# Slots and gates kept in SBUF, and eight gather buffers in the last stage of a mixture-of-experts layer

### What does this kernel compute?

```python
logits = xt @ router_w + router_b
top_vals, top_idx = lax.top_k(logits, 4)
gates = jax.nn.softmax(top_vals, axis=-1)
# ... the rows of each expert go through its SwiGLU ...
out = out.reshape(cap, D) * slot_weight[:, None]
y = zeros((T + 1, D)).at[slot_token].add(out)[:T]
h = h + y
return h * rsqrt(mean(h * h, axis=-1) + 1e-5) * final_norm_g      # 1024 x 1024, float32
```

### What was edited?

The gates get an SBUF tensor that lives, as `slots_i` already does, until the last stage, and the last stage takes both from there; the stores to DRAM and the loads from it are gone, with their waits. The last stage's gather buffers (`yg`) and `h2` buffers (`hr`) grow from two tiles to eight, with a semaphore for each tile, so that GpSimd issues all 32 gathers without a wait. The load of `h2` for tile t+2 waits until that of tile t has landed, and stands in SyncE's order ahead of the store of tile t.

```diff
 def stage_route(...):
-        gate = sb("r_gate", [P, OT, TOP])
...
-        @block.sync
-        def _(sp):
-            sp.wait_ge(s_gate, 1)
-            sp.dma_start(scr["gate"].rearrange("(t p) c -> p t c", p=P), gate[:, :, :]).then_inc(s_st, 16)
-            sp.wait_ge(s_slot, 1)
-            sp.dma_start(scr["slot"].rearrange("(t p) c -> p t c", p=P), slots_i[:, :, :]).then_inc(s_st, 16)
-            sp.wait_ge(s_st, 32)
...
-def stage_combine(nc, io, out, scr):
+def stage_combine(nc, io, out, scr, slot, gate):
...
-        slot = sb("c_slot", [P, OT, TOP], U32)
-        gate = sb("c_gate", [P, OT, TOP])
-        yg = sb("c_yg", [P, 2, TOP, D])
-        hr = sb("c_hr", [P, 2, D])
+        yg = sb("c_yg", [P, OT, TOP, D])
+        hr = sb("c_hr", [P, OT, D])
...
         @block.sync
         def _(sp):
             sp.dma_start(g_bc[:, :], io["final_norm_g"].partition_broadcast(P)).then_inc(s_in, 16)
-            sp.dma_start(slot[:, :, :], scr["slot"].rearrange("(t p) c -> p t c", p=P)).then_inc(s_in, 16)
-            sp.dma_start(gate[:, :, :], scr["gate"].rearrange("(t p) c -> p t c", p=P)).then_inc(s_in, 16)
-            sp.dma_start(hr[:, 0, :], scr["h2"][0:P, :]).then_inc(s_h[0], 16)
+            for t in range(2):
+                sp.dma_start(hr[:, t, :], scr["h2"][t * P:(t + 1) * P, :]).then_inc(s_h[t], 16)
             for t in range(OT):
-                if t + 1 < OT:
-                    if t >= 1:
-                        sp.wait_ge(s_res, t)
-                    sp.dma_start(hr[:, (t + 1) % 2, :],
-                                 scr["h2"][(t + 1) * P:(t + 2) * P, :]).then_inc(s_h[(t + 1) % 2], 16)
+                if t + 2 < OT:
+                    sp.wait_ge(s_h[t], 16)
+                    sp.dma_start(hr[:, t + 2, :],
+                                 scr["h2"][(t + 2) * P:(t + 3) * P, :]).then_inc(s_h[t + 2], 16)
                 sp.wait_ge(s_res, t + 1)
                 sp.dma_start(out[0, t * P:(t + 1) * P, :], res[:, t % 2, :]).then_inc(s_out[t % 2], 16)
...
         @block.gpsimd
         def _(pool):
-            pool.wait_ge(s_in, 48)
             for t in range(OT):
-                if t >= 2:
-                    pool.wait_ge(s_sum, t - 1)
                 for c in range(TOP):
-                    pool.indirect_dma_start(out=yg[:, t % 2, c, :], out_offset=None, in_=scr["y"],
+                    pool.indirect_dma_start(out=yg[:, t, c, :], out_offset=None, in_=scr["y"],
                                             in_offset=bass.IndirectOffsetOnAxis(ap=slot[:, t, c:c + 1], axis=0)
-                                            ).then_inc(s_y[t % 2], 16)
+                                            ).then_inc(s_y[t], 16)
...
         @block.vector
         def _(dve):
             ch = Chain(dve, s_acc)
-            dve.wait_ge(s_in, 48)
+            dve.wait_ge(s_in, 16)
             for t in range(OT):
                 b = t % 2
-                dve.wait_ge(s_h[b], 16 * (t // 2 + 1))
-                dve.wait_ge(s_y[b], 16 * TOP * (t // 2 + 1))
+                dve.wait_ge(s_h[t], 16)
+                dve.wait_ge(s_y[t], 16 * TOP)
...
```

More of the change, by code:

```diff
@@ L1682, in stage_recur, with stage_route @@
     return used
-def stage_route(nc, io, scr, ident, items, n_items, slots_i, token, lg, idx0):
+def stage_route(nc, io, scr, ident, items, n_items, slots_i, gate, token, lg, idx0):
     used = []
@@ L1734, in stage_route @@
         s_ge = sem("r_gates_exp")
-        s_gate = sem("r_gates_ready")
         s_m = sem("r_chosen_ready")
         s_rank = sem("r_rank_ready")
-        s_slot = sem("r_slots_ready")
         s_id = sem("r_item_ids_ready")
@@ L1743, in stage_route @@
         s_z = sem("r_table_zeroed")
-        s_st = sem("r_stored")
         block = ctx.enter_context(nc.Block())
-        @block.sync
-        def _(sp):
-            sp.wait_ge(s_gate, 1)
-            sp.dma_start(scr["gate"].rearrange("(t p) c -> p t c", p=P), gate[:, :, :]).then_inc(s_st, 16)
-            sp.wait_ge(s_slot, 1)
-            sp.dma_start(scr["slot"].rearrange("(t p) c -> p t c", p=P), slots_i[:, :, :]).then_inc(s_st, 16)
-            sp.wait_ge(s_st, 32)
         @block.gpsimd
@@ L1790, in _ @@
             dve.tensor_tensor(gate[:, :, :], gate[:, :, :], gsum[:, 1, :].unsqueeze(2).to_broadcast([P, OT, TOP]),
-                              ALU.mult).then_inc(s_gate, 1)
+                              ALU.mult)
             dve.wait_ge(s_pc, POOL_SET)
@@ L1859, in _ @@
                 ch.link(dve.tensor_reduce(slots[:, :, c], prod[:, :, :], AX.X, ALU.add))
-            dve.tensor_copy(slots_i[:, :, :], slots[:, :, :]).then_inc(s_slot, 1)
+            dve.tensor_copy(slots_i[:, :, :], slots[:, :, :])
             for q in range(LISTED):
@@ L2511, in stage_combine @@
         s_in = sem("c_tables_landed")
-        s_h = [sem(f"c_h_landed{b}") for b in range(2)]
-        s_y = [sem(f"c_rows_gathered{b}") for b in range(2)]
+        s_h = [sem(f"c_h_landed{t}") for t in range(OT)]
+        s_y = [sem(f"c_rows_gathered{t}") for t in range(OT)]
         s_acc = sem("c_sum_chain")
@@ L2554, in _ @@
             ch = Chain(dve, s_acc)
-            dve.wait_ge(s_in, 48)
+            dve.wait_ge(s_in, 16)
             for t in range(OT):
                 b = t % 2
-                dve.wait_ge(s_h[b], 16 * (t // 2 + 1))
-                dve.wait_ge(s_y[b], 16 * TOP * (t // 2 + 1))
+                dve.wait_ge(s_h[t], 16)
+                dve.wait_ge(s_y[t], 16 * TOP)
                 for c in range(TOP):
-                    ins = dve.scalar_tensor_tensor(out=hr[:, b, :], in0=yg[:, b, c, :], scalar=gate[:, t, c:c + 1],
-                                                   in1=hr[:, b, :], op0=ALU.mult, op1=ALU.add)
+                    ins = dve.scalar_tensor_tensor(out=hr[:, t, :], in0=yg[:, t, c, :], scalar=gate[:, t, c:c + 1],
+                                                   in1=hr[:, t, :], op0=ALU.mult, op1=ALU.add)
                     if c < TOP - 1:
@@ L2571, in _ @@
                     dve.wait_ge(s_out[b], 16 * (t // 2))
-                dve.scalar_tensor_tensor(out=res[:, b, :], in0=hr[:, b, :], scalar=st[:, b, 3:4], in1=g_bc[:, :],
+                dve.scalar_tensor_tensor(out=res[:, b, :], in0=hr[:, t, :], scalar=st[:, b, 3:4], in1=g_bc[:, :],
                                          op0=ALU.mult, op1=ALU.mult).then_inc(s_res, 1)
@@ L2582, in _ @@
                     act.wait_ge(s_sq, t)
-                act.activation(sq[:, :], hr[:, b, :], ACT.Square, accum_out=st[:, b, 0:1]).then_inc(s_sq, 1)
+                act.activation(sq[:, :], hr[:, t, :], ACT.Square, accum_out=st[:, b, 0:1]).then_inc(s_sq, 1)
                 act.wait_ge(s_var, t + 1)
@@ L2596, in hybrid_layer @@
         slots_i = ctx.enter_context(nc.sbuf_tensor("slots_i", [P, OT, TOP], U32))
+        gate = ctx.enter_context(nc.sbuf_tensor("gates", [P, OT, TOP], F32))
         token = ctx.enter_context(nc.sbuf_tensor("token_ids", [P, OT], I32))
@@ L2613, in hybrid_layer @@
         clear(nc, stage_recur(nc, io, scr, ident, lg))
-        stage_route(nc, io, scr, ident, items, n_items, slots_i, token, lg, idx0)
+        stage_route(nc, io, scr, ident, items, n_items, slots_i, gate, token, lg, idx0)
         stage_experts(nc, io, scr, ident, ident16, items, n_items, slots_i, token, idx0)
-        stage_combine(nc, io, out, scr)
+        stage_combine(nc, io, out, scr, slots_i, gate)
 SCRATCH = {
     "h": ((LP, D), F32), "proj": ((LP, IN_COLS), F32), "att": ((LP, ATT_HEADS * HD), F32),
-    "h2": ((SEQ, D), F32), "xn": ((SEQ, 2 * D), F16), "gate": ((SEQ, TOP), F32),
-    "slot": ((SEQ, TOP), U32), "token": ((TABLE, 1), I32), "y": ((SLOTS, D), F32),
+    "h2": ((SEQ, D), F32), "xn": ((SEQ, 2 * D), F16), "token": ((TABLE, 1), I32), "y": ((SLOTS, D), F32),
 }
```

### What did one profiled run look like?

How to read it: one execution, slowest core, us unless ns; L and a number is a source line. 1 busy time by engine, 2 the same in 40 slices (tenths; PEclk the granted TensorE clock), 3 DMA queues, 4 the chain that set the end, 5 groups by cost and what they waited for, 6 DMA issues and landing times. The chain is left out here.

```text
span 2873.3 us, 64272 instructions
## 1 busy us (share of the span) xinstructions
PE 2441.0 (85%) x26137; PEld 1916.3 (67%) x26137; DVE 2014.5 (70%) x2751; ACT 1480.3 (52%) x2077; POOL 296.8 (10%) x368
## 2 busy tenths in 40 slices
PE   6839998988995589999945999999999999999940
PEld 5725555544553344444425999999999999999940
DVE  4136899987852544434345888888888999999936
ACT  4033333332223323222204778778888899999831
POOL 0011000000000000000005111011100001000013
PEclk9959999999997578777866999999999999999975
DMA  5242543410002312121108999999999999999937
GB/s 187 79 146 69 159 132 98 117 45 37 30 30 103 116 43 79 56 77 48 55 23 269 333 331 320 325 343 337 349 352 357 367 399 398 399 401 405 391 143 278
DMA packets 169017, 590.79 MB, mean 206 GB/s; under 512 B 20304, under 2 KB 26072, under 8 KB 167832
## 3 DMA queue, kind: packets, MB, share of 16 engines
q1 hardware_dynamic: 135096, 472.96, 45.5%
q0 software_dynamic: 33760, 115.60, 11.9%
HBM read 508.28 MB, written 80.23 MB: 205 GB/s over the span
## 5 line engine op out<-in xcount | busy, mean ns | idle before, releaser
L2070 DVE SCALAR_TENSOR_TENSOR e_w<-e_raw,e_w 128x2048 f16<-128x2048 f32 x384 | 876.2, 2289 | 120.3 <-ACT e_w L2066 116.0
L2066 ACT ACTIVATE e_w<-e_raw 128x2048 f16<-128x2048 f32 x384 | 738.8, 1937 | 149.3 <-PE e_acc L2230 98.8
L2230 PE MATMUL e_acc<-e_xT,e_w 128*128 128x128 f16 (+2 forms) x12288 | 764.4, 224 | 5.6 <-ACT e_yT L2426 2.0
L2230 PEld LDWEIGHTS e_acc<-e_xT,e_w 128*128 128x128 f16 x12288 | 754.4, 98 | 7.8 <-DVE e_w L2070 2.3
L2230 PE MATMUL e_acc<-e_a,e_w 128*128 128x128 f16 (+2 forms) x6144 | 385.6, 225 | 3.7 <-DVE e_a L2326 3.7
L2230 PEld LDWEIGHTS e_acc<-e_a,e_w 128*128 128x128 f16 x6144 | 376.8, 98 | 3.8 <-DVE e_w L2070 3.8
L906 PE MATMUL a_ps_x<-a_fw,xnT 128*128 128x512 f16 x840 | 200.8, 381 | 0.0
L906 PE MATMUL a_ps_l<-a_fw,xnT 128*128 128x512 f16 x792 | 191.0, 384 | 9.6 <-ACT a_fst L786 9.6
L659 DVE MAX8 a_top<-a_score 128x8 f32<-128x272 f32 (+6 forms) x224 | 188.6, 842 | 5.8
L660 DVE MATCH_REPLACE8 a_score<-a_top,a_score 128x272 f32<-128x272 f32 (+6 forms) x224 | 184.9, 825 | 0.0
L906 PEld LDWEIGHTS a_ps_l<-a_fw,xnT 128*128 128x128 f16 x792 | 78.5, 102 | 94.4 <-issue 20.8
(11 more groups left out here) (296 smaller groups left out, 2953.2 us busy)
## 6 DMA issues: line engine op xcount, KB each, us to landing
e_raw<-in_w_gate SPq DMA_DIRECT2D x128, 1024.0 KB, 8.3
e_raw<-in_w_up SPq DMA_DIRECT2D x128, 1024.0 KB, 7.1
e_raw<-in_w_down SPq DMA_DIRECT2D x128, 1024.0 KB, 8.1
scratch_y<-a_start SPq DMA_DIRECT2D x8, 2400.0 KB, 21.5
scratch_proj<-a_fst POOLq DMA_DIRECT2D x68, 256.0 KB, 2.3
a_fraw<-in_w_in POOLq DMA_DIRECT2D x16, 1024.0 KB, 5.9
m_big<-scratch_proj POOLq DMA_DIRECT2D x8, 1024.0 KB, 6.1
scratch_y<-e_yr POOLq DMA_DIRECT2D x16, 512.0 KB, 7.8
```

What stands on the lines that cost most here:

```text
L2066: act.activation(w[:, n % RING, 0, :, :], raw[:, n % RAW, :, :], ACT.Copy, scale=WS).then_inc(s_hi, 1)
L2070: dve.scalar_tensor_tensor(out=w[:, n % RING, 1, :, :].rearrange("p k f -> p (k f)"), in0=raw[:, n % RAW, :, :].rearrange("p k f -> p (k f ...
L2230: last = pe.matmul(bank[:, o:o + cap], w[:, n % RING, wp, k, f * P:(f + 1) * P], x[:, s * KPB + k, xp, 0:cap], start=first, stop=done)
```

### How fast was the old version?

| | us |
|---|---|
| median of 3 runs | 2879.27 (2878.48 to 2883.59) |
| profiled execution, its own time | 2874.82 |
| its span in the profile | 2873.3 |
| first DMA issue of the last stage, from the span's start | 2781.97 |
| last VectorE instruction of the last stage, start | 2868.85 |

### What did the forecast say?

VectorE's sums were taken to set the last stage's end, with DMA almost binding. Savings of 4.4 and 5.5 us (9.9) less a 2.4 us DMA charge gave 7.5 us: 2879.3 to 2871.8 us, range 2867.5 to 2876.5.

### What happened to the run time?

The kernel needs nearly the same time, 0.24% less.

| | before | after |
|---|---|---|
| median of 22 runs, us | 2879.48 | 2872.84 |
| ratio to before, 95% interval | | 0.9976, 0.9965 to 0.9986 |
| profiled execution: its time, its span, us | 2874.82, 2873.3 | 2872.37, 2870.8 |
| last stage, first DMA issue to the span's end, us | 91.33 | 83.54 |

A forecast was written before the change was run, and what follows sets the result against it.

The forecast's parts named there:

- VectorE sets the end: Last stage: from the first sum VectorE sets the end, 8.33 us per tile with rows landed, 66.6 us for eight.
- The waits between tiles go: Last stage: three waits before tiles, because a gather waits for the sum two tiles back, are removed: 5.5 us.
- The tables' round trip: Last stage's start: without the tables' trip through DRAM, gathers could start 4.9 us earlier, counted as 4.4 us.
- The stage becomes almost bound by DMA: Last stage: about 69 us of traffic lands the last rows about 2853.5, VectorE wants them at 2851.3; 2.4 us charged.
- The stores and their wait in the routing stage: Routing stage: two small stores and their wait run beside VectorE's work on the lists, counted as 0.
- The forecast danger: Last stage: 32 queued gathers starve h2 loads and stores or run slower; 2881 us with stalls per tile; slower given 0.03.

### Why was the prediction right?

**The main cause.** The kernel gained 6.6 us (4.0 to 10.1), and its last stage 7.8 us in the profiled executions, chiefly because VectorE no longer waits for gathers between tiles. Two gather buffers let GpSimd ask for a tile's rows only after the sum two tiles back; with two gather buffers put back into the changed kernel, and nothing else undone, three waits of 2.12, 1.97 and 2.23 us were back and the last stage took 90.3 us instead of 83.5 (91.3 before). With the tables alone kept in SBUF the stage was 89.6 us and the kernel 0.9995 of before (0.9981 to 1.001); with the larger gather and h2 buffers alone 87.05 us and 0.9985 (0.9971 to 0.9999).

**"VectorE sets the end, 8.33 us for a tile whose rows are there, and eight tiles pace the stage": right.** After the change the sums start 8.32 us apart from the first to the last, and 65.34 us lie between the first sum and the last scaling.

**"The waits between tiles go, 5.5 us": right, a little small.** The stretch from the first sum to the last scaling shrank from 71.47 to 65.34, by 6.1 us; a fourth, small wait of 0.25 us and a few tenths between instructions were left out of the sum.

**"The tables' round trip is worth 4.4 us": mis-sized, it gave 1.6.** The first gather did start 4.25 us earlier in the stage, but its landing took 2.7 us longer, 13.1 us to the first sum where it had been 10.4. I had allowed 0.5 us for sharing. Before, the norm weights' load was done while the stage waited for the tables, and only the h2 loads of tiles 0 and 1 ran beside the first gathers; now the norm weights and the h2 load of tile 2 do so too. The loads' queue between the first gather and the first sum, before and after (packets, MB, share of the engines):

```profile
q1 hardware_dynamic: 260, 0.93, 24.6%
q1 hardware_dynamic: 576, 2.10, 44.8%
```

The 1.17 MB more are 2.8 us at the 413 GB/s that this kernel held later, an estimate that fits the 2.7 us. With all of these but tile 0's held back until the first rows had landed, the first sum came 9.8 us after the first gather and the stage took 81.1 us: three loads of 512 KB cost 3.4 us there, and the load of tile 2 alone, which two h2 buffers put off until after the first sum, 1.3 us (first sum at 12.57 instead of 13.85 us). The Trainium skill, "DMA: Bandwidth & Descriptors", section "Issuing engines are not separate DMA queues", says that DMAs of SyncE and GpSimd end on the same 16 engines and interleave; by that rule a load issued beside a gather takes engine time from it, and the traces agree: 3.4 us for three loads of 512 KB.

**"The stage becomes almost bound by DMA, charge 2.4 us": wrong, it cost nothing.** I had taken the engines' time of the kernel before, 71.9 us for 25.7 MB, as what the bytes need. (The two times that the charge compares, rows there at 2853.5 and wanted at 2851.3, are 2.2 us apart, not 2.4, and the 2 us of landing in the first came from no row.) At that rate, 25.73 MB in 71.9 us or 358 GB/s, the engines would indeed fall behind the 378 GB/s that VectorE uses up (3.15 MB for a tile each 8.32 us, an estimate). But the changed kernel spent only 64.5 us of engine time and ran at 413 GB/s, where the kernel before had a mean of 321 over the same part of the stage; it fell away near 2848 us, 11 us before the last sum started. Of the 7.4 us that went, about 1.8 belong to the 2080 small packets of the two tables: with the tables alone kept in SBUF the engines spent (52.3% + 25.9%) x 89.6 = 70.1 us, and with the buffers alone 66.4. The rest, about 5.5 us, came with the queued gathers: before, they came in bursts of four behind a wait. The rate went with the number of gather buffers and not with tables or h2 buffers: 303 to 321 GB/s with two (where the engines were also idle in part), 383 with three (about the pace at which VectorE asks), 407 to 413 with eight. Why a packet takes less of an engine's time when more gathers are queued, no run here separates; that stays open. The same page of the Trainium skill, section "Specifications", gives a memory limit of about 358 GB/s for a core, worked out as half of the 716 GB/s of a stack that two cores share. Here one core runs, and it kept 413 GB/s for 46 us, so that share did not bound it.

**"The stores and their wait in the routing stage are worth nothing": right.** From the slots to the experts' first weight load 9.59 us passed before and 9.60 after.

**The sum.** 7.5 us was forecast, and the stage gave 7.8: the round trip counted 2.8 us too high, the DMA charge 2.4 too high, the waits 0.6 too low. The forecast of 2871.8 us stands close to the 2872.84 measured in part by luck, because two errors of nearly equal size pointed opposite ways. The forecast danger, that 32 queued gathers starve the h2 loads, did not come: the landing of the eight h2 loads went from 8.4 to 7.9 us in the median and from 8.7 to 9.5 at the longest, and no sum waited for them.

### What carries over to other kernels?

When a consumer waits briefly every second tile for a double-buffered fetch, take a third buffer first: three gather buffers gave the same stage, 83.6 us, as eight. Do not take a rate from a trace whose requests come in bursts behind waits as the rate that the change will be bound by. And a transfer moved to the start of a stage competes with what else is issued there: put the first tile's needs first (with the norm weights and the later h2 loads held back, the stage took 81.1 us against 83.5, one profiled execution of each).

### What did the runs show of the hardware?

With the same bytes and the same 128-row gathers of 4 KB rows, the DMA engines moved 312 GB/s with two tiles of gathers allowed in flight, 383 with three and 413 with all. With two, part of the difference is idle engines (a share of 0.87), but packets also took longer: all traffic of the stage took 69.6 us of engine time there, 66.0 with three and 64.5 with all. With three, the engines' share was 0.99 although VectorE's need of about 378 GB/s set the pace. Tables of 32 KB in 2080 small packets took about 1.8 us of all engines. In the kernel before, a stretch with the engines' share at 1.02 moved 350 GB/s (columns: stretch, length, busy time of PE, PEld, DVE, ACT, POOL with counts, granted clock, DMA share, GB/s):

```profile
2806.91:2815.79 8.88, 0.00 (x0) 0.00 (x0) 5.37 (x6) 1.55 (x4) 4.61 (x5) 0.50 1.02 350
```

In the changed kernel the same share moved 415:

```profile
2830.00:2835.00 5.00, 0.00 (x0) 0.00 (x0) 3.26 (x4) 1.55 (x4) 0.81 (x1) 0.50 1.02 415
```

A full share of busy time was thus no proof here that the engines ran at their best rate.
